# A two-layer encoder step on one core: the first tile pair of each FFN and mixer taken from unnormalised sums, and the first part of the mixer laid out anew

**Trace summary.** The page is one execution under the profiler, slowest core; times in us unless marked ns, Lnnn a source line. Parts: engine busy times, 40 slices in busy tenths (PEclk is TensorE's granted clock), DMA queues, the critical chain, the costliest instruction groups (busy, mean ns, idle before and its releaser), DMA issues.

```text
span 1179.6 us, 20683 instructions
## 1 busy us (share of the span) xinstructions
PE 1147.2 (97%) x8670; PEld 1109.1 (94%) x8670; DVE 648.8 (55%) x851; ACT 520.0 (44%) x711; POOL 103.9 (9%) x92
## 2 busy tenths in 40 slices
PE   7999999999999999999999999999999999999996
PEld 6999999889898999999999999998898989999995
DVE  5454544667766645544475454455767575554443
ACT  5334333354654543443364434335446564344332
POOL 1000000210063000000100000010103510000001
PEclk9999999999999999999999999999999999999998
DMA  8445444441433554444534544443323335444431
GB/s 335 161 161 178 143 165 159 160 145 59 138 109 109 179 178 147 173 161 161 169 124 172 175 150 164 161 168 128 128 81 134 114 105 210 151 174 157 158 114 41
DMA packets 28099, 176.95 MB, mean 150 GB/s; under 512 B 3264, under 2 KB 4352, under 8 KB 10240
## 3 DMA queue, kind: packets, MB, share of 16 engines
q1 hardware_dynamic: 26288, 170.18, 42.3%
q0 software_dynamic: 1744, 5.81, 1.4%
HBM read 171.72 MB, written 4.25 MB: 149 GB/s over the span
## 4 chain that ended last, share of the span: by engine, by line
PE 91%; DVE 5%; ACT 2%; issue 1%; DMA 1%; SPq 0%; DVEq 0%; ACTq 0%
PE ps L457 25%; PE ps L458 25%; PE ps L459 25%; PE ps L496 1%; PE ps L501 1%; PE ps L497 1%; PE ps L889 1%; PE ps L887 1%; PE ps L888 1%; ACT w_high L1056 1%; PE ps L871 1%; PE ps L876 1%; PE ps L872 1%; DMA raw<-weights 1%; DVE z L1450 1%
## 5 line engine op out<-in xcount | busy, mean ns | idle before, releaser
L457 PE MATMUL ps<-x_high,w_high 128*128 128x288 f32 x1584 | 473.2, 299 | 8.8 <-DVE x_low L1761 5.9
L1339 DVE TENSOR_TENSOR w_low<-raw,w_high 128x2048 fp32r<-128x2048 f32 (+3 forms) x152 | 332.3, 2186 | 249.9 <-ACT w_high L1056 249.8
L459 PE MATMUL ps<-x_high,w_low 128*128 128x288 f32 x1584 | 468.3, 296 | 0.0
L458 PE MATMUL ps<-x_low,w_high 128*128 128x288 f32 x1584 | 468.1, 295 | 0.0
L1056 ACT ACTIVATE w_high<-raw 128x2048 fp32r<-128x2048 f32 (+2 forms) x167 | 304.6, 1828 | 128.3 <-PE ps L459 119.0
L457 PEld LDWEIGHTS ps<-x_high,w_high 128*128 128x128 f32 x1584 | 298.8, 189 | 10.1 <-DVE x_low L1761 6.0
L458 PEld LDWEIGHTS ps<-x_low,w_high 128*128 128x128 f32 x1584 | 298.6, 189 | 0.3
L459 PEld LDWEIGHTS ps<-x_high,w_low 128*128 128x128 f32 x1584 | 298.8, 189 | 0.0
L459 PE MATMUL ps<-hid_high,w_low 128*128 128x288 f32 x704 | 208.5, 296 | 0.0
L458 PE MATMUL ps<-hid_low,w_high 128*128 128x288 f32 x704 | 208.3, 296 | 0.0
L457 PE MATMUL ps<-hid_high,w_high 128*128 128x288 f32 x704 | 207.7, 295 | 0.0
(11 more groups left out here) (289 smaller groups left out, 1026.8 us busy)
## 6 DMA issues: line engine op xcount, KB each, us to landing
raw<-weights SPq DMA_DIRECT2D x139, 1024.0 KB, 4.9
raw<-weights SPq DMA_DIRECT2D x16, 768.0 KB, 4.4
raw<-weights SPq DMA_DIRECT2D x4, 968.0 KB, 4.7
raw<-weights SPq DMA_DIRECT2D x6, 512.0 KB, 3.6
out_k<-kT POOLq DMA_DIRECT2D x2, 864.0 KB, 4.7
raw<-weights SPq DMA_DIRECT2D x2, 640.0 KB, 5.0
hT<-x_in SPq DMA_DIRECT2D x4, 288.0 KB, 5.3
out_y<-hT SPq DMA_DIRECT2D x4, 288.0 KB, 2.1
```

The costliest lines, as they stand in the source:

```text
L457: pe.matmul(out, wh, xh, start=first, stop=False, skip_group_check=True)
L458: pe.matmul(out, wh, xl, start=False, stop=False, skip_group_check=True)
L459: return pe.matmul(out, wl, xh, start=False, stop=last, skip_group_check=True)
L1339: dve.tensor_tensor(wl, r, wh.bitcast(F32), ALU.subtract).then_inc(low_ready, 1)
```

**Timings so far.**

| what | value |
|---|---|
| time, median of 3 | 1181.95 us |
| the profiled execution's own time | 1181.46 us |
| its span in the trace | 1179.6 us |
| granted PE clock over the span | 0.995 of full |
| busy: PE / DVE / ACT / POOL | 1147.2 / 648.8 / 520.0 / 103.9 us |
| chain that ended last, by engine | PE 91%, DVE 5%, ACT 2% |
| ACT, high part of a weight chunk (line 1056) | x167, mean 1.83 us |
| DVE, low part of a weight chunk (line 1339) | x152, mean 2.19 us |
| PE's waits between 17.5 us and the end of the last product | 11.4 us in the profile's list of waits |

**Computes.**

```python
def encoder_layer(h, mixer, ln_g, ln_b, f_gate, f_up, f_down):
    h = layer_norm(DN_ALPHA * h + 0.5 * swiglu(h, f_gate[0], f_up[0], f_down[0]), ln_g[0], ln_b[0])
    o, state = mixer(h)
    h = layer_norm(DN_ALPHA * h + o, ln_g[1], ln_b[1])
    h = layer_norm(DN_ALPHA * h + 0.5 * swiglu(h, f_gate[1], f_up[1], f_down[1]), ln_g[2], ln_b[2])
    return h, state

def layer_norm(x, g, b):
    mu = jnp.mean(x, -1, keepdims=True)
    var = jnp.mean(jnp.square(x - mu), -1, keepdims=True)
    return (x - mu) * lax.rsqrt(var + LN_EPS) * g + b

def swiglu(x, w_gate, w_up, w_down):        # D_FF = 2816
    return (jax.nn.silu(x @ w_gate) * (x @ w_up)) @ w_down
```

**Change tried.** Each of the five inner boundaries gets an early tile pair. While PE still has the sums to make, it multiplies the first weight chunk of the next product by z times the norm's gain (not yet centred, not yet divided by the standard deviation), with two more columns, gain and bias, so that 290 columns give at once the raw product and the two numbers per output row by which mean and bias are put in afterwards. DVE and ACT make the split operand `zx_high`, `zx_low` for it, and DVE corrects the result (`early_gate`, `early_queries`). `EARLY_FFN = 1` or `EARLY_MIX = 3` of the 8 slices of this product stand before the statistics matmuls, the rest behind them. The eight matmuls of `KEEP_CLOCK` that ran after the statistics, into an unused bank, are gone. The mixer boundary's statistics now use four matmuls like the others, where it had eight. The remaining first tiles are `first_two` over chunks 1 and 2 in the FFN, and `first_pair` over chunk 1 in the mixer, interleaved there with the token-major product slice by slice. The token-major product covers the 256 prompt tokens only; the 32 sample tokens are made by `sample_tokens`: 8 plain float32 matmuls from the unsplit weights, four slices into four groups of 32 output rows, which a matmul by `add_four` adds up. For that the raw buffers of the two chunks are held until it is done. Copies of shared keys move from POOL to ACT. The diff, cut to its core:

```diff
-TURN, ALONE = 6, 2
-KEEP_CLOCK = 8
-TURNS = (GU_CHUNKS - 2 * ALONE) // TURN
-assert TURNS * TURN + 2 * ALONE == GU_CHUNKS and TURN % NRAW == 0 and TURN % NSPLIT == 0
+TURN, ALONE = 6, 4
+TURNS = (GU_CHUNKS - ALONE) // TURN
+assert TURNS * TURN + ALONE == GU_CHUNKS and TURN % NRAW == 0 and TURN % NSPLIT == 0
+EARLY = (0, 1, 2, 3, 4)
+EARLY_FFN, EARLY_MIX = 1, 3
+ZW = SEQ + DEC + 2
...
+                if local in (TM_AT + NRAW, TM_AT + NRAW + 1):
+                    sp.wait_ge(v_parts_ready, l + 1)
...
-                pool.wait_ge(roped, ROPED * l + 2)
-                pool.tensor_copy(kT[64:128, KI, 0:TOK], kT[0:64, KI, 0:TOK]).then_inc(k_shared, 1)
-                pool.tensor_copy(kT[0:64, KB, 0:TOK], kT[64:128, KB, 0:TOK]).then_inc(k_shared, 1)
...
-                    for t in range(2):
+                    for t in (1, 2):
...
-            def stats_most(n):
+            def stats(n):
                 if n == 0:
                     pe.wait_ge(const_landed, 8 * 16)
+                first = (0 if n not in EARLY else EARLY_MIX if n % 3 == 1 else EARLY_FFN)
+                for k in range(first):
+                    early_tile(n, k)
+                mean, square = stat_banks(n)
                 pe.wait_ge(zsum_ready, n + 1)
-                if n % 3 != 1:
...
+                pe.matmul(mean, ones, zsum[:, 0, :], start=True, stop=False, skip_group_check=True)
+                pe.wait_ge(zsqsum_ready, n + 1)
+                pe.matmul(square, ones, zsqsum[:, 0, :], start=True, stop=False, skip_group_check=True)
                 pe.wait_ge(z_ready, 5 * (n + 1))
                 pe.matmul(mean, ones, z[:, 7, :], start=False, stop=True, skip_group_check=True).then_inc(mean_ready, 1)
                 pe.wait_ge(zsq_ready, 5 * (n + 1))
                 pe.matmul(square, ones, zsq[:, 1, :], start=False, stop=True, skip_group_check=True).then_inc(stat_ready, 1)
-                if n < 3 * DEPTH - 1:
...
+                if n in EARLY:
+                    for k in range(first, KD):
+                        early_tile(n, k)
+            def early_tile(n, k):
+                c = next_chunks(n)
+                _, wh, wl = (a.rearrange("p (g k n) -> p g k n", g=2, k=KD) for a in chunk(c % LAYER_CHUNKS))
+                if k == 0:
+                    pe.wait_ge(low_ready, c + 1)
+                    pe.wait_ge(z_ready, 5 * n + 3)
+                pe.wait_ge(zx_low_ready, KD * early_before(n) + k + 1)
+                for g in range(2):
+                    mm = three(ps[:, gate_bank(0) + g, 0:ZW], wh[:, g, k, :], wl[:, g, k, :], zx_high[:, k, :], zx_low[:, k, :],
+                               k == 0, k == KD - 1)
+                    if k == KD - 1 and (g == 1 or n % 3 == 0):
+                        mm.then_inc(chunk_used if g == 1 else half_ready, 1)
...
+                def first_pair(k):
+                    wh, wl = weights_of(1)
                     pe.wait_ge(x_high_ready, KD * event + k + 1)
-                    both = []
...
+                    if k == 0:
+                        pe.wait_ge(low_ready, l * LAYER_CHUNKS + fm_local(1) + 1)
+                    outs = [ps[:, tile_bank(t), 0:TOK] for t in FM_TILES[1]]
+                    for j, out in enumerate(outs):
+                        pe.matmul(out, wh[:, j, k, :], x_high[:, k, :], start=(k == 0), stop=False, skip_group_check=True)
+                        pe.matmul(out, wl[:, j, k, :], x_high[:, k, :], start=False, stop=False, skip_group_check=True)
                     pe.wait_ge(x_low_ready, KD * event + k + 1)
-                    for out, wh, j in both:
-                        mm = pe.matmul(out, wh, x_low[:, k, :], start=False, stop=(k == KD - 1), skip_group_check=True)
+                    for j, out in enumerate(outs):
+                        mm = pe.matmul(out, wh[:, j, k, :], x_low[:, k, :], start=False, stop=(k == KD - 1), skip_group_check=True)
                         if k == KD - 1:
                             mm.then_inc(half_ready if j == 0 else chunk_used, 1)
+                def token_weights(k):
+                    return (a.rearrange("p (k n) -> p k n", k=4)[:, k % 4, :] for a in chunk(TM_AT + k // 4)[1:])
                 def token_major(k):
-                    _, wh, wl = (a.rearrange("p (k n) -> p k n", k=4) for a in chunk(TM_AT + k // 4))
+                    wh, wl = token_weights(k)
                     if k % 4 == 0:
                         pe.wait_ge(low_ready, l * LAYER_CHUNKS + TM_AT + k // 4 + 1)
-                    for b, (lo, hi) in enumerate(((0, 128), (128, 256), (256, 288))):
...
+                    for b in range(2):
+                        out, toks = ps[:, TM_BANK[b], 0:V_TOK], slice(128 * b, 128 * b + 128)
+                        pe.matmul(out, x_high[:, k, toks], wh, start=(k == 0), stop=False, skip_group_check=True)
+                        pe.matmul(out, x_high[:, k, toks], wl, start=False, stop=False, skip_group_check=True)
+                        mm = pe.matmul(out, x_low[:, k, toks], wh, start=False, stop=(k == KD - 1), skip_group_check=True)
                     if k % 4 == 3:
                         mm.then_inc(chunk_used, 1)
+                def sample_tokens():
+                    pe.wait_ge(h_ready, KD * event)
+                    for k in range(KD):
+                        w = chunk(TM_AT + k // 4)[0].rearrange("p (k n) -> p k n", k=4)[:, k % 4, :]
+                        rows = slice(32 * (k % 4), 32 * (k % 4) + 32)
+                        mm = pe.matmul(ps[rows, TM_BANK[2], 0:V_TOK], hT[:, k, SEQ:TOK], w, start=(k < 4), stop=(k >= 4),
+                                       skip_group_check=True)
+                    mm.then_inc(v_parts_ready, 1)
...
-                    first_four(k)
-                for k in range(KD):
+                for k in range(3):
+                    first_pair(k)
                     token_major(k)
-                    if k == 1:
+                for k in range(3, KD):
+                    first_pair(k)
+                for k in range(3, KD):
+                    token_major(k)
+                    if k == 5:
                         swap(l, 0, SWAP_AT[0])
-                    if k == 4:
-                        swap(l, 1, SWAP_AT[1])
+                swap(l, 1, SWAP_AT[1])
+                sample_tokens()
                 indexer_second_block(l)
                 indexer_first_block(l)
+                pe.wait_ge(v_parts_copied, l + 1)
+                pe.matmul(ps[0:32, TM_BANK[2], 0:V_TOK], add_four, v_parts, start=True, stop=True).then_inc(v_added, 1)
                 for i in range(2, FM_CHUNKS):
...
-                out_projection(l, WO_AT + 2, 1, 6, BOTH).then_inc(chunk_used, 1)
...
+                out_projection(l, WO_AT + 2, 1, 2, BOTH).then_inc(chunk_used, 1)
+                out_projection(l, WO_AT + 3, 0, 0, BOTH).then_inc(wo_ready, 1)
+                out_projection(l, WO_AT + 3, 1, 6, BOTH, (0,)).then_inc(tile6_ready, 1)
+                out_projection(l, WO_AT + 3, 1, 6, BOTH, (1,)).then_inc(chunk_used, 1)
...
+            def early_high(n, j):
+                if n in EARLY:
+                    act.activation(zx_high[:, j, 0:TOK], z[:, j, :], ACT.Copy,
+                                   scale=gb[:, n // 3, n % 3, 0, j:j + 1]).then_inc(zx_high_ready, 1)
...
                 act.activation(msq[:, :], stat_banks(n)[0], ACT.Square, scale=1.0 / D_MODEL).then_inc(msq_ready, 1)
+                if n in EARLY:
+                    act.activation(minus_mean[:, :], stat_banks(n)[0], ACT.Copy, scale=-1.0 / D_MODEL).then_inc(mean_copied, 1)
+                    high_until(next_chunks(n) + NSPLIT)
...
+                        if which == 0 and j == 3:
+                            high_until(next_chunks(n) + NSPLIT + 1)
+                    high_until(next_chunks(n) + NSPLIT + (n in EARLY))
...
-                to_rope(0, 0)
-                to_rope(0, 1)
+                act.wait_ge(early_scaled, early_before(3 * l) + 1)
+                for j in range(2):
+                    act.activation(rope_x[:, 0, j, :], silu_g[:, j, :], ACT.Identity,
+                                   bias=shift[:, j, 1:2]).then_inc(proj_copied, 1)
                 to_rope(1, 0)
-                high_until(base + 4)
+                to_rope(1, 1)
                 high_until(base + 5)
-                to_rope(1, 1)
-                high_until(base + 6)
                 act.wait_ge(chunk_used, base + 4)
-                for b in (1, 0, 2):
-                    rows = 32 if b == 2 else 128
-                    act.activation(v_tok[0:rows, b, :], ps[0:rows, TM_BANK[b], 0:V_TOK], ACT.Copy).then_inc(values_copied, 1)
+                for b in (1, 0):
+                    act.activation(v_tok[:, b, :], ps[:, TM_BANK[b], 0:V_TOK], ACT.Copy).then_inc(values_copied, 1)
+                act.wait_ge(roped, ROPED * l + 2)
+                act.activation(kT[64:128, KI, 0:TOK], kT[0:64, KI, 0:TOK], ACT.Copy).then_inc(k_shared, 1)
+                act.wait_ge(v_parts_ready, l + 1)
```

(139 more changed lines are left out.)

101 lines of the change are left out of this document (34 added, 67 removed).

**Forecast.** PE was taken to bound the kernel almost everywhere. Savings of 12 us (FFN boundaries), 7 (mixer boundaries) and 5 (sample tokens), less 7 of mixer losses, gave 17 us less: 1165 us, range 1156 to 1174.

**Outcome.** Change in run time: -1.3%.

The changed kernel takes 1165.99 us (median of 4 runs, 1165.74 to 1167.02) against 1181.88 us: 15.9 us less, a ratio of 0.9866 with a 95% interval of 0.9851 to 0.9881. The forecast was 1165 us.

A forecast was written before the change was run, and what follows sets the result against it.

The forecast's parts named there:

- The FFN boundaries: At three boundaries after an FFN, early-pair matmuls behind the statistics close nearly all of the gap: 4 us saved each.
- The clock-keeping matmuls: At boundary n = 0, counted within the 4.1 us of lost PE time that the early pair's matmuls would fill.
- The mixer boundaries: At two boundaries after a mixer, 4 us of matmuls stand behind the statistics, 1.5 us wait left: 3.6 us saved each.
- The sample tokens: In the mixer, float32 matmuls run four at a time plus an adding one replace 24 matmuls: 2.6 us saved per layer.
- The losses in the mixer's first part: In the mixer, DVE's tile time, a less hidden second swap and two waiting weight loads: 3.5 us lost per layer together.
- VectorE's pace: In the mixer, pairs are used in 0.8 us per slice where DVE needs about 1.5 us for a tile; part of 3.5 us.
- The second swap: In the mixer, this swap has less work to hide it; part of the 3.5 us lost per layer, no own size.
- weight loads: In the mixer, two of them wait for the sample tokens; part of the 3.5 us lost per layer, no own size.

**Why the prediction was right.**

**Main cause.** The kernel became 15.9 us faster (1181.88 to 1165.99 us) because TensorE now multiplies a tile pair that was due anyway, 6.4 us of it at each of five boundaries, while VectorE and ScalarE make mean, standard deviation and the first normalised tile. Before, TensorE spent that time waiting and on matmuls that only kept its clock up. By the traces this gave about 4.3 us at each boundary behind an FFN and 1.3 to 1.5 at each behind a mixer. With the same instructions but the whole pair ahead of the statistics after each FFN, the kernel took 1187.44 us: three waits of 5.1 to 5.3 us opened and the clock fell behind them.

**The FFN boundaries: 4 us each forecast, 4.3 to 4.4 measured.** The forecast took the gap of before as 1.05 us of wait before the statistics and 3.1 us behind them, and said that 5.6 us of products behind the statistics would just cover a way of 5.5 us. The trace after shows the last early product at 233.14 and the first normalised one at 233.27 us, no idle time between, with the tile ready at 232.80. The changed kernel's lead over the old one grows from 4.51 to 8.87 us over one such boundary.

**The clock-keeping matmuls.** The old kernel ran eight matmuls into an unused bank (1.9 us) behind each statistics. The forecast counted them as lost time that the change frees, and said nothing of the clock; that is right only because the early pair takes over their task. Left out alone, in the kernel before, they made it 6.6 us slower (1188.51 us): the first product waited 2.90 us and TensorE then ran at 0.50 of its clock. In the changed kernel the granted clock is 1.00 across all five boundaries. This agrees with the Trainium skill, "TensorE: Matmul & The Clock Gate", section "Part 1: The HAM clock gate", by which the array runs at 2.4 or 1.2 GHz and activity releases the throttle.

**The mixer boundaries: 3.6 us each forecast, 1.3 and 1.5 measured.** This term was mis-sized. The forecast took 3.05 us behind the statistics, 0.5 of wait and 1.9 for four statistics matmuls that go away, and left 1.5 us of wait; these figures give 3.95 and not the 3.6 that it wrote. The four matmuls did go. But the trace has 3.3 us of waits where 1.5 were left, in four pieces, and about 1 us more around them that the list of waits does not show: from the end of the mixer's last product (364.61 us) to the first normalised one (377.25) pass 12.6 us, and without the pair (6.4) and the statistics (1.9) 4.3 are lost, where the old kernel, counted in the same way, lost 5.8.

Two of the waits were not foreseen. TensorE waits 1.01 us for the result bank that VectorE must first read for the third pair of tiles of z, the sums ahead of the norm, because VectorE is busy with splits for the early pair and half a weight chunk's low part. With nearly all of that low part left out the wait went and the kernel took 1164.01 us, 1.0 us less per boundary. And it waits 0.87 us for the sum of squares: with the four matmuls gone, GpSimd makes three additions in a row behind the third pair's squares where it made one (in that run from 365.27 to 368.92 us); this wait stayed. That it comes from this is read from the trace and was not tested by a run of its own. Moving the half chunk to a later place gained nothing (1167.64 us): the wait for the first normalised tile grew from 1.26 to 2.19 us.

**The sample tokens: 2.6 us per layer forecast, 2.5 measured.** Four groups of 32 output rows do run together: 8 float32 matmuls of 484 columns take 1.83 us, and the adding one alone 0.93, for 5.25 us before. The Trainium skill describes this in "TensorE: Matmul & The Clock Gate", section "Part 3: Packing small matmuls — row/col tiling"; the trace agrees.

**The losses in the mixer's first part: 3.5 us per layer forecast, about 2.2 measured, partly for other reasons.** The forecast named three causes and did not say what each costs. VectorE's pace was feared and did not bind: from 233.27 to 252.5 us no row of TensorE shows a wait. The second swap, the matmuls that exchange feature halves for the rotation of the key, does stand too late and cost 1.06 us per layer, a wait for the copy of the rotated key; with that swap one slice earlier, the kernel took 1163.96 us. A wait for a weight chunk cost 0.93 us; the forecast expected weight loads to wait for the sample tokens, but in a run that does not hold their buffers the wait stayed at 0.93. In the chain of the trace the chunk's high part starts only behind another ScalarE copy; that was not tested.

So the new layout and its cheaper sample tokens come out nearly even in the first part: 50.8 us (44.4 and the 6.4 of the pair done earlier) against 51.05 from the first normalised product to the scores of attention C. Still, with the sample tokens put back alone, the kernel took 1175.61 us: TensorE has 5.0 us more work, and the two waits for the key grow by 3.5 us together.

**The sum.** 12 + 7 + 5 - 7 = 17 us was forecast; about 13 + 3 + 5 - 4.5 came by these rounded terms, 15.9 as measured. The mixer boundaries fell short by 4 us, and smaller losses and slightly larger FFN gaps made up for most of them. The mechanism was right; that the total was closer than its terms is luck.

**What to carry to other kernels.**

Before a norm, a product can be started on the sums themselves if the mean and the scale can be applied to its result; what counts is how many of its instructions stand behind the last statistic, and they should last as long as the way to the first normalised tile. A busy TensorE is not yet a useful one: here its listed waits stayed at 11 to 12 us, and the time came out of matmuls that only filled gaps. In this kernel gaps of 2.9 us cost more than their length, because the clock fell behind them, so fillers should not be removed until real work stands in their place. Where another engine has to feed the early work, look at that engine's queue at exactly this place: at the mixer boundaries of this kernel, where VectorE and GpSimd were in the way, 1.4 us came of the 3.6 that were expected.

**What the runs showed of the hardware.**

- The granted clock fell to 0.50 to 0.65 behind waits of TensorE of 2.2 us (in the profiled execution with the half chunk moved, at n = 1), 2.8 us (in one layer of two), 2.9 us and 5.1 us, and stayed at 1.00 behind waits of up to 1.3 us. With the clock-keeping matmuls left out, a wait of 1.1 us ended 5 us before the one of 2.9 did; behind the latter the clock was 0.65 and 0.50 in two stretches of 2 us and then 1.00. Behind the 5.1 us wait at n = 0 it was 0.50 over 6 us.
- VectorE and GpSimd held each other up: a VectorE subtraction of 32 columns took 1.47 us while GpSimd added, and 0.18 us otherwise. In the kernel before, a copy of 64 x 288 elements took GpSimd 2.54 us beside a VectorE subtraction and 0.42 us alone:

```profile
256.76 2.54 POOL L421 COPY kT<-kT 64x288 f32<-64x288 f32 x1 [31.21 <-DVE kT L1518]
259.36 0.42 POOL L422 COPY kT<-kT 64x288 f32<-64x288 f32 x1
```

```profile
256.73 2.29 DVE L1339 TENSOR_TENSOR w_low<-raw,w_high 128x2048 fp32r<-128x2048 f32 x1
```

The Trainium skill says so in "SBUF — State Buffer", section "SBUF: two separate sides": the port pair that the two share is an exclusive lock, and the loser blocks. These numbers agree.
